# RMS scale applied to what the projections put out instead of to what goes into them, in a single-core kernel of three transformer blocks

**Profile.** One profiled execution on the slowest core, in us unless ns is written; L12 is line 12 of the kernel. 1 busy time (PEld: TensorE's weight loads), 2 busy tenths in 40 slices (PEclk: granted clock), 3 DMA queues, 4 the chain that ended last, 5 costly groups with the idle time before them and its releaser, 6 DMA issues. The chain is left out here.

```text
span 2180.3 us, 27474 instructions
## 1 busy us (share of the span) xinstructions
PE 2060.7 (95%) x10545; PEld 1638.2 (75%) x10545; DVE 1037.6 (48%) x1555; ACT 838.7 (38%) x1301; POOL 132.3 (6%) x136
## 2 busy tenths in 40 slices
PE   7999879999999999889999999999998899999998
PEld 5686637888878787556788878778786678888786
DVE  7421742544443452653554543344655347565632
ACT  4533153332332454652432332344653334333323
POOL 0000001000000100440000000100041010000001
PEclk9999799999999999899999999999999999999999
DMA  4420012333322251002333323233110033323221
GB/s 163 133 78 1 1 39 95 108 97 96 96 90 96 66 153 56 1 1 78 97 94 99 94 90 105 59 97 87 49 40 2 1 97 97 106 87 106 88 96 39
DMA packets 135401, 167.69 MB, mean 77 GB/s; under 512 B 28307, under 2 KB 102536, under 8 KB 135304
## 3 DMA queue, kind: packets, MB, share of 16 engines
q1 hardware_dynamic: 134598, 166.12, 24.5%
q10 hardware_dynamic: 705, 0.25, 0.0%
HBM read 164.24 MB, written 2.10 MB: 76 GB/s over the span
## 5 line engine op out<-in xcount | busy, mean ns | idle before, releaser
L178 PE MATMUL bank<-h_hi,w_hi 128*128 128x512 f32 (+1 forms) x2256 | 874.7, 388 | 19.7 <-DVE h_lo L315 6.7
L180 PE MATMUL bank<-h_hi,w_lo 128*128 128x512 f32 (+1 forms) x2256 | 873.0, 387 | 0.0
L179 PE MATMUL bank<-h_lo,w_hi 128*128 128x512 f32 (+1 forms) x2256 | 873.0, 387 | 0.0
L142 DVE TENSOR_TENSOR w_lo<-raw,w_hi 128x1024 fp32r<-128x1024 f32 x306 | 371.7, 1224 | 779.4 <-ACT w_hi L136 778.1
L136 ACT CAST w_hi<-raw 128x1024 fp32r<-128x1024 f32 x306 | 318.6, 1048 | 759.7 <-PE bank L178 751.3
L178 PEld LDWEIGHTS bank<-h_hi,w_hi 128*128 128x128 f32 x2256 | 425.0, 188 | 114.5 <-issue 15.6
L180 PEld LDWEIGHTS bank<-h_hi,w_lo 128*128 128x128 f32 x2256 | 424.7, 188 | 86.4
L179 PEld LDWEIGHTS bank<-h_lo,w_hi 128*128 128x128 f32 x2256 | 425.0, 188 | 84.9
L259 POOL TENSOR_TENSOR keep<-keep 128x512 f32<-128x512 f32 x30 | 41.9, 1395 | 1492.8 <-ACT keep L252 1491.1
L165 PE MATMUL bank<-level,ident 128*128 128x512 f32 x174 | 82.2, 621 | 10.7 <-ACT h_words L2590 3.8
L1198 ACT COPY keep<-bank 128x512 f32<-128x512 f32 x88 | 51.8, 589 | 75.6 <-PE bank L180 74.4
(11 more groups left out here) (441 smaller groups left out, 1776.3 us busy)
## 6 DMA issues: line engine op xcount, KB each, us to landing
raw<-in_w_up SPq DMA_DIRECT2D x176, 256.0 KB, 3.0
raw<-in_w_down SPq DMA_DIRECT2D x44, 512.0 KB, 3.2
raw<-in_w_ffn_up SPq DMA_DIRECT2D x88, 256.0 KB, 3.0
raw<-in_w_mix_in SPq DMA_DIRECT2D x24, 512.0 KB, 3.7
raw<-in_w_ffn_down SPq DMA_DIRECT2D x22, 512.0 KB, 3.4
raw<-in_w_mem_kv SPq DMA_DIRECT2D x16, 512.0 KB, 5.7
raw<-in_a_w_in SPq DMA_DIRECT2D x16, 512.0 KB, 3.8
raw<-in_a_w_out SPq DMA_DIRECT2D x8, 512.0 KB, 6.0
```

What stands on the lines that cost most here:

```text
L142: dve.tensor_tensor(k.w_lo[n % RING][:, :], k.raw[n % RING][:, :], k.w_hi[n % RING][:, :].bitcast(F32), ALU.subtract)\
L178: a = pe.matmul(out, sh, mh, start=first, stop=False)
L179: pe.matmul(out, sh, ml, start=False, stop=False)
L180: c = pe.matmul(out, sl, mh, start=False, stop=last)
```

**Old kernel.**

| what | value |
|---|---|
| time, median of 3 runs (lowest to highest) | 2185.49 us (2180.16 to 2185.61) |
| profiled execution: its time, its span | 2182.03 us, 2180.3 us |
| TensorE busy | 2060.7 us, 95% of the span |
| VectorE busy | 1037.6 us, 48% |
| ScalarE busy | 838.7 us, 38% |
| GpSimd busy | 132.3 us, 6% |
| mean granted TensorE clock | 0.973 of full |

**Reference program.**

```python
def rmsnorm(x, g):
    xf = x.astype(F32)
    y = xf * lax.rsqrt(jnp.mean(xf * xf, axis=-1, keepdims=True) + EPS)
    return y.astype(x.dtype) * g
...
def conv_ffn(h, w_up, conv_w, conv_b, w_down):
    T = h.shape[1]
    a, b = jnp.split(h @ w_up, 2, axis=-1)
    a_pad = jnp.pad(a, ((0, 0), (CONV_WIDTH - 1, 0), (0, 0)))
    a = sum(a_pad[:, j:j + T] * conv_w[j] for j in range(CONV_WIDTH)) + conv_b
    return (jax.nn.silu(a) * b) @ w_down
...
        x = x + conv_ffn(rmsnorm(x, g_ffn[l]), w_up[l], conv_w[l], conv_b[l], w_down[l])
    return rmsnorm(x, g_final)
```

**Change tried.**

`h` is now `x` times the gain, without rstd; rstd multiplies each projection's result as it is read out of PSUM, by VectorE (ScalarE did those copies before) or, where tokens lie on partitions, by ScalarE with a column of rstd. Tiles 0 to 5 of the residual are summed, and tiles 0 to 3 split, in the stage that produces them, and tiles 6 and 7 in the next; the matmul that sums the squares stands inside the first group of the next stage. The matmuls on constants at the five boundaries are gone. For the two norms in a row both scales are had from two sums over the same squares, one weighted by the squared gain. In the FFN, VectorE also reads the gate's other half out into SBUF. The small constants are laid together so that the weight buffers begin at multiples of 128 bytes.

```diff
-def pe_group(k, pe, t, tiles, h_from=None):
+def pe_group(k, pe, t, tiles, h_from=None, aside=None, rstd_by=None):
     def before(i, kk):
+        if kk == 0 and rstd_by is not None and t + i in (6, 7):
+            pe.wait_ge(k.rstd_ready.sem, k.rstd_ready.at(rstd_by))
...
+        if aside is not None and c == aside[0]:
+            aside[1]()
...
+def dve_sums(k, dve, ho, tiles):
+    for kk in tiles:
+        dve.wait_ge(k.tile_full.sem, ho.full + kk + 1)
+        dve.tensor_tensor(k.xT[:, kk, :], k.xT[:, kk, :], bank(k, kk)[:, :], ALU.add).then_inc(k.tile_free.sem, 1)
+def act_next(k, act, ho, gain, tiles, squares, free=None):
+    for kk in sorted(set(tiles) | set(squares)):
+        act.wait_ge(k.tile_free.sem, ho.added + kk + 1)
+        if kk in tiles:
+            if free is not None:
+                act.wait_ge(k.ring.used, free(kk))
+            act.activation(k.h_hi[:, kk, :], k.xT[:, kk, :], ACT.Copy, scale=gain(kk)).then_inc(k.h_rounded.sem, 1)
+        if kk in squares:
+            act.activation(k.sq[:, kk, :], k.xT[:, kk, :], ACT.Square, scale=1024 ** -0.5).then_inc(k.sq_ready.sem, 1)
...
+def dve_next(k, dve, ho, gain, tiles):
+    for kk in tiles:
+        dve.wait_ge(k.h_rounded.sem, ho.rounded + kk + 1)
+        dve.scalar_tensor_tensor(k.h_lo[:, kk, :], k.xT[:, kk, :], gain(kk), k.h_hi[:, kk, :].bitcast(F32),
+                                 ALU.mult, ALU.subtract).then_inc(k.h_ready.sem, 1)
+def pool_sums(k, pool, ho, tiles, last):
+    for kk in tiles:
+        pool.wait_ge(k.sq_ready.sem, ho.squared + kk + 1)
+        before = k.sq[:, 0, :] if kk == 1 else k.sums[:, :]
+        ins = pool.tensor_tensor(k.sums[:, :], before, k.sq[:, kk, :], ALU.add)
+        if kk == last:
+            ins.then_inc(k.sq_added.sem, 1)
+        else:
+            k.pool_chain.link(pool, ins)
+def pe_sums(k, pe, ho, b=7):
+    pe.wait_ge(k.sq_added.sem, ho.summed + 1)
+    pe.matmul(bank(k, b)[:, :], k.ones[:, :], k.sums[:, :], start=True, stop=True).then_inc(k.sums_full.sem, 1)
...
+def pe_rstd_columns(k, pe, b=7):
+    for tt in range(4):
+        mm = pe.matmul(bank(k, b)[:, tt:tt + 1], k.rstd[:, tt * P:(tt + 1) * P], k.ident[:, 0:1], start=True, stop=True)
+    mm.then_inc(k.sums_full.sem, 1)
...
-            act_load_ln(k, act)
-            act_new_squares(k, act, range(4))
-            split_hi(k, act, first + 10)
-            act_new_squares(k, act, range(4, 8))
+            for c in range(2):
+                pair = (2 * c, 2 * c + 1)
+                act_next(k, act, ho, gain, pair, pair, lambda kk: first + 5 + kk // 2)
+                split_hi(k, act, first + 9 + c)
+            act_next(k, act, ho, gain, (), (4, 5))
         @block.gpsimd
         def _(pool):
-            pool_new_sums(k, pool)
+            pool_sums(k, pool, ho, range(1, 4), 7)
         @block.tensor
         def _(pe):
             t = pe_group(k, pe, 0, [feature_tile(k, m * P) for m in range(4)], 0 if split else None)
             pe_group(k, pe, t, [feature_tile(k, m * P) for m in range(4)])
-            pe_new_sums(k, pe)
-            pe_used(k, pe)
         @block.vector
         def _(dve):
...
                 for c in range(4):
                     split_lo(k, dve, first + c + 1)
                     dve_split(k, dve, lambda kk: k.catT[:, kk, :], 2 * c, tiles=(2 * c, 2 * c + 1))
-            split_lo(k, dve, first + 4)
-            for g in range(2):
-                split_lo(k, dve, first + (7, 10)[g])
-                for t in range(4 * g, 4 * g + 4):
-                    dve.wait_ge(k.tile_full.sem, k.tile_full.at(t + 1))
-                    dve.tensor_tensor(k.xT[:, t, :], k.xT[:, t, :], bank(k, t)[:, :], ALU.add).then_inc(k.tile_free.sem, 1)
-                split_lo(k, dve, first + (8, 10)[g])
-    k.advance(tile_full=8, tile_free=8, sq_ready=8, sq_added=1)
+            split_lo(k, dve, first + 7)
+            dve_sums(k, dve, ho, range(4))
+            split_lo(k, dve, first + 8)
+            for c in range(2):
+                dve_next(k, dve, ho, gain, (2 * c, 2 * c + 1))
+                split_lo(k, dve, first + 9 + c)
+            dve_sums(k, dve, ho, (4, 5))
...
+                    if g == 1 and i == 2 and kk == 0:
+                        pe.wait_ge(k.rstd_ready.sem, k.rstd_ready.at(1))
                 for c in range(4):
+                    if g == 0 and c == 2:
+                        pe_sums(k, pe, now)
...
-            pe_warm(k, pe, 5)
-            act_norm(k, act)
+            act_next(k, act, now, gain, range(4, 8), (6, 7))
             split_hi(k, act, first + 4)
-            act.wait_ge(cleared.sem, cleared.at(2 * sides))
-            def copies(f, reg):
-                for s in range(sides):
-                    act.wait_ge(k.tile_full.sem, plus(k.tile_full.at(2 * f + s + 1), reg, 8))
-                    if f >= 2:
-                        sig = (conv_a, conv_b)[s]
-                        act.wait_ge(sig.sem, plus(sig.at(f - 1), reg, 4))
-                    act.copy(pad[s][f % 2][:, 2:514], bank_of(f, s)[:, :]).then_inc(padded.sem, 1)
+            act_rstd(k, act, b=7)
...
+                act_next(k, act, ho, after, range(4), range(6), lambda kk: down0 + 20)
         @block.vector
         def _(dve):
-            dve_norm(k, dve, gain)
+            dve_sums(k, dve, now, (6, 7))
+            dve_next(k, dve, now, gain, range(4, 8))
             split_lo(k, dve, first + 4)
+            dve.wait_ge(cleared.sem, cleared.at(2 * sides))
+            dve.wait_ge(k.rstd_ready.sem, k.rstd_ready.at(1))
...
+                    dve.wait_ge(k.tile_full.sem, plus(k.tile_full.at(2 * f + s + 1), reg, 8))
+                    k.dve_chain.link(dve, dve.tensor_tensor(src[:, 2:514], bank_of(f, s)[:, :], k.rstd[:, :], ALU.mult))
...
+            def other_side(f, reg):
+                dve.wait_ge(k.tile_full.sem, plus(k.tile_full.at(2 * f + 2), reg, 8))
+                dve.tensor_tensor(acc[1][f % 2], bank_of(f, 1)[:, :], k.rstd[:, :], ALU.mult).then_inc(conv_b.sem, 1)
...
+                for o in range(6):
+                    dve_sums(k, dve, ho, (o,))
+                    if 1 <= o < 5:
+                        dve_next(k, dve, ho, after, (o - 1,))
...
-            dve_normed(k, dve, x, x, VEC_ROWS["g_final"], 512)
-            dve.wait_ge(k.rstd_ready.sem, k.rstd_ready.at(2))
-            dve_normed(k, dve, lambda kk: k.sq[:, kk, :], x, VEC_ROWS["w_norm_mix_2"], 512, 0)
+            dve_sums(k, dve, now, (6, 7))
+            dve_next(k, dve, now, gain, range(4, 8))
+            split_lo(k, dve, first + 4)
+            for kk in range(8):
+                dve.wait_ge(k.sq_ready.sem, now.squared + kk + 1)
+                share = k.mixed[:, 8 + kk:9 + kk]
+                if kk == 0:
+                    L(dve.tensor_scalar(weighted, k.sq[:, kk, :], share, None, ALU.mult))
+                    continue
+                ins = dve.scalar_tensor_tensor(weighted, k.sq[:, kk, :], share, weighted, ALU.mult, ALU.add)
+                if kk < 7:
+                    L(ins)
+            ins.then_inc(k.sq_added.sem, 1)
...
+            for kk in range(8):
+                dve.scalar_tensor_tensor(x(kk), x(kk), k.vec(VEC_ROWS["g_final"] + kk), k.sums[:, :], ALU.mult, ALU.mult)
...
+            def both_sums():
+                pe.wait_ge(k.sq_added.sem, now.summed + 2)
+                pe.matmul(bank(k, 6)[:, :], k.ones[:, :], k.sums[:, :], start=True, stop=True)
+                pe.matmul(bank(k, 7)[:, :], k.ones[:, :], weighted, start=True, stop=True).then_inc(k.sums_full.sem, 1)
             features = [feature_tile(k, m * P) for m in range(4)]
-            t = pe_group(k, pe, 0, features, 0)
-            t = pe_group(k, pe, t, features[0:2] + [token_tile(k, tt, lambda w: w[:, 256:512], 256) for tt in range(4)])
+            t = pe_group(k, pe, 0, features, 0, (3, both_sums))
+            pe.wait_ge(k.rstd_ready.sem, k.rstd_ready.at(1))
+            pe_rstd_columns(k, pe)
+            t = pe_group(k, pe, t, features[0:2] + [token_tile(k, tt, lambda w: w[:, 256:512], 256) for tt in range(4)], rstd_by=3)
...
-        k.eps, k.spare, k.valid = sb("eps", [P, 1]), sb("spare", [P, 1]), sb("valid", [P, 1])
+        small = sb("small", [P, 32])
+        k.eps, k.eps2, k.spare, k.valid = (small[:, i:i + 1] for i in range(4))
+        k.mixed = small[:, 16:32]
         k.rstd = sb("rstd", [P, 512])
-        k.dist, k.dist_cmp = sb("dist", [P, 512]), sb("dist_cmp", [P, 4 * 31])
+        k.dist, k.dist_cmp = sb("dist", [P, 512]), sb("dist_cmp", [P, 184])[:, 0:4 * 31]
...
```

More of the change, by code:

```diff
@@ new lines, in pe_sums, with pe_last_sums @@
+def pe_sums(k, pe, ho, b=7):
+    pe.wait_ge(k.sq_added.sem, ho.summed + 1)
+    pe.matmul(bank(k, b)[:, :], k.ones[:, :], k.sums[:, :], start=True, stop=True).then_inc(k.sums_full.sem, 1)
+def pe_last_sums(k, pe, ho):
+    pe.wait_ge(k.sq_added.sem, ho.summed + 1)
+    pe.matmul(bank(k, 0)[:, :], k.ones[:, :], k.sums[:, :], start=True, stop=False)
+    for kk in (6, 7):
```

(157 more changed lines are left out.)

167 lines of the change are left out of this document (68 added, 99 removed).

**Forecast.** TensorE was taken to bound the dense stages, except at boundaries. About 55 us of boundary time, less 3.5 us for stage switches, 5.4 us for sums and 4 us for transposes and waits, left about 42 us gain: 2144 us, range 2131 to 2162.

**After the run.** Run time went down by 1.6%.

The changed kernel takes 2148.38 us (median; 2144.35 to 2149.44) against 2185.14 us (2180.16 to 2185.61): ratio 0.984, 95% interval 0.9825 to 0.9855, 36.8 us less. The forecast was 2144 us, range 2131 to 2162.

A forecast was written before the change was run, and what follows sets the result against it.

The forecast's parts named there:

- The boundaries: Five stage boundaries: about 55 us between last and first matmuls beyond the normal pace, nearly all of which goes.
- the switch of stage: Time that stays at each of five boundaries when the stage changes: about 0.7 us each, 3.5 us.
- What moves into the groups: Work added inside the matmul groups: sum matmuls, 5.4 us, and rstd transposes with short waits, an estimated 4 us.
- six sum matmuls: Float32 matmuls inside the groups that sum the squares, at 0.9 us each, 5.4 us.
- transposes of rstd and short waits: Two sets of small rstd transposes and short waits for rstd, an estimated 4 us.
- VectorE still feeds TensorE: Third FFN: four more read-outs, 2.9 us on top of 14.1 per group, make VectorE 80% busy; TensorE stays fed.
- The read-out order in the input stages: NSA and mixed input stages: their new read-out order may cost a few microseconds.
- The alignment: Weight buffers' alignment should change little, as the pace is even in both operand roles.
- The strongest way to the other side: VectorE's in-order queue makes TensorE wait over 1.5 us in 33 up-projection groups, 50 us, about 2193 us; slower: chance 0.03.

**Why the prediction was right, and where it was short.**

The main cause: at five stage boundaries the first projection matmul no longer waits for the norm. The intervals between the last matmul of one stage and the first of the next fell from 56.1 to 4.3 us in all, 51.8 us, and about 15 us of that were given back elsewhere. Both halves of the change act on the same wait. With rstd moved to the read-out but no tile split ahead the kernel took 2162.22 us, ratio 0.9901 to the kernel before; with tiles split ahead too, 0.984. With tiles split ahead but the first matmul made to wait for rstd it took 2227.34 us in its one run, slower than before. That run also puts GpSimd's adds ahead of the first matmul; but in the kernel before too rstd was ready only 6.45 us behind the last matmul, 2.31 us ahead of the first, so with rstd still awaited the split ahead could have saved no more than 2.31 us there. Moving rstd is thus what the gain needs, and the split ahead adds about 13 us to it.

- **The boundaries.** The forecast counted 55 us of waits, of which 3.5 us stay for the switch of stage: 51.5 us. Measured: 51.8 us; what stays is 0.86 us per boundary, start to start, 0.63 us beyond the pace of one matmul.
- **What moves into the groups.** Forecast: six sum matmuls, 5.4 us, and 4 us for transposes of rstd and short waits, 9.4 us together. Measured: 2.8 us in the three FFNs (0.94 us each, the one sum), 2.7 us in the NSA input, 3.8 us in the first part of the mixed input: 9.2 us.
- **VectorE still feeds TensorE.** The forecast was that VectorE, busy 80% with its new read-outs, would still keep TensorE fed. Right in the FFN loops: over 174 us of the third FFN's loop VectorE went from 62% to 74% while TensorE started 770 matmuls in both, and the up-projection grew by no more than the sum. The 80% were high mostly because they started from a window of 20 us in which VectorE was busier (13.25 us) than in the one ahead of it (11.86). Wrong at that FFN's end: VectorE's queue does two read-outs ahead of the low part of the down-projection's operand and two more ahead of the last feature tile, the wait grew from 1.92 to 3.25 us, and the matmuls behind it were delayed by 1.5 us more, 2.8 us in all, as much as four read-outs of 0.69 us. Averaging VectorE's load over a loop said nothing of the one place where TensorE waits for its queue's end.
- **The read-out order in the input stages.** The forecast said that it may cost a few microseconds, but put no term for it into the sum. This is the step that was mis-sized: in the mixed input it cost 4.45 us, because four read-outs, which ScalarE had done at once, stood in VectorE's queue behind 5.3 us of work that nothing waited for. With those read-outs moved ahead of it, the interval was 14.16 us again, as before the change, and the kernel took 2143.43 us.
- **The alignment.** Forecast: little. The kernel before with only the new layout: ratio 0.9997, interval 0.9987 to 1.0006.
- **The strongest way to the other side**, TensorE waiting 1.5 us in each up-projection group, did not come: no such wait shows in the loops.

So 41.5 us were forecast (the sum gave 42.1) and 36.8 us measured. The two losses in VectorE's queue, 4.45 us, which a run showed to be order, and 2.8 us, whose cause is read from the traces, take the sum to about 34.9 us. The profiled runs differ by 34.4 us, and the measured 36.8 us has an interval of 32 to 38 us.

The Trainium skill, in "Perfetto Trace Analysis", section "Optimization Strategy", says to find the gaps between slices on the engine that limits a kernel, see which semaphore ends each, and make that dependency start sooner. This trace agrees, with one caution: at these boundaries the gaps were hardly visible as idle time (0.4 us ahead of the first matmul), since sums and matmuls on constants filled them; the start times of the useful matmuls showed 8.8 us.

**What to carry to other kernels.**

A scale per token commutes with the projection, so it can be applied to the result: then the reduction behind it runs beside the first matmuls instead of ahead of them, and operand tiles can be split as soon as each residual tile is final. When read-outs move to an engine with an in-order queue, look at each place where another engine waits for that queue, and put the read-out ahead of work that nothing waits for; the average load doesn't show it. Where such a wait must stay, count the slower matmuls that may come behind it too.

**What the runs showed of the hardware.**

A pause of 0.86 us at each boundary left TensorE's pace at 0.23 us per matmul. Where no tile was split ahead, the pause was 2.81 us with nothing on TensorE; at the first boundary four matmuls behind it still came at that pace, then some eight at 0.43 us, with a granted clock of 0.64 in those 4 us: the levels of 2.4 and 1.2 GHz. All five boundaries of that run showed it, so the 1.95 us that the pause grew cost 1.5 to 1.6 us more behind it. In the kernel before, sums and matmuls on constants filled 8.8 to 20.4 us at the same places and the granted clock stayed at 1.00.

The length of a pause did not settle the pace behind it. At the third FFN's turn from up- to down-projection, 1.92 us of idle time were followed by full pace in the kernel before, and by eight matmuls at 0.43 us in the same kernel with only the constants laid out anew (granted clock 0.57 from 2036 to 2040 us). There 3.25 us were followed by half pace in the changed kernel (0.60 in the 4 us from 2004.5), and by full pace (1.00 in the 4 us behind the wait) in the run in which the first matmul of a stage awaits rstd.

VectorE and GpSimd slowed each other. At the first boundary of the changed kernel (timeline of VectorE, the same four operations with their shortest, median and longest time in ns, timeline of GpSimd):

```profile
377.75 5.87 DVE L292 SCALAR_TENSOR_TENSOR h_lo<-xT,vecs,h_hi 128x512 fp32r<-128x512 f32 x4
...
L292 DVE SCALAR_TENSOR_TENSOR h_lo<-xT,vecs,h_hi x4: 745/1785/1786, 377.8 to 381.8; 128x512 fp32r<-128x512 f32 x4
...
376.53 6.54 POOL L301 TENSOR_TENSOR tail<-tail,keep 128x512 f32<-128x512 f32 x4 [6.47 <-POOLq L846]
```

Four splits took 5.87 us: the first 0.74 us, the other three 1.79 each. GpSimd's adds took 1.64 us each on average, against 1.29 us for most in the kernel before. Where the first matmul awaits rstd, at the NSA input, the split that ran beside GpSimd's memsets took 0.75 us, and the last two, beside its adds, 1.76 each. The Trainium skill, in "SBUF — State Buffer", section "Who interferes with whom", says that a VectorE instruction with two SBUF inputs contends with a GpSimd instruction that reads SBUF, and calls the port pair that they share an exclusive lock. The trace agrees that they contend; but one after the other the eight would take 4 x 0.74 + 4 x 1.29 = 8.1 us and took 7.1 us from the first start to the last end, so they overlapped in part, as far as GpSimd's rough spans can say. Here it cost nothing: TensorE waited for neither.
